# Second-block queries and keys projected with tokens on partitions and transposed afterwards, with the blocks in the order keys, values, queries, values

### Which function is being tuned?

```python
h = modulate_2(rms_norm_2(x, p['norm1']), sh1, sc1)
hc = modulate_2(rms_norm_2(xc, p['norm1']), csh1, csc1)
w_q, w_k, w_v = jnp.split(w_qkv, 3, axis=1)
q = rms_norm_2(split_heads(h @ w_q), q_gain)      # norm over the 64 numbers of a head
k = rms_norm_2(split_heads(h @ w_k), k_gain)
v = split_heads(h @ w_v)
kc = rms_norm_2(split_heads(hc @ w_k), k_gain)
vc = split_heads(hc @ w_v)
y = neighbourhood_attention(q, k, v, kc, vc, rpb) @ w_o
```

### What does the change do?

Keys and queries are made as the values are: a block of weights holds two of the eight contraction tiles by 512 features, the tokens are the stationary side, and a bank holds 128 tokens x 512 features (12 such units). The squares are summed along the free axis by VectorE, the unit is scaled out of its bank by VectorE into `rows_of`, TensorE turns it by four transposes, and ScalarE copies it with the gain into `keysT` or `querT`. The order of the weight blocks is 8 of keys, 4 of values, 8 of queries, 4 of values. The first four key blocks are run over twice, first for the context tokens and then for those of x. The sixteen sums of modulation blocks are done by the eleventh block.

```diff
-W_K2 = W_FF1 + 3 * FT
-W_Q2 = W_K2 + KT
-W_V2 = W_Q2 + KT
-W_OUT2 = W_V2 + KT
+W_QKV, N_QKV = W_FF1 + 3 * FT, 24
+W_K2, W_V2, W_Q2, W_V2B = W_QKV, W_QKV + 8, W_QKV + 12, W_QKV + 20
+W_OUT2 = W_QKV + N_QKV
+QKV_SUMS = [1, 1, 1, 1, 1, 2, 2, 2, 1, 2, 2] + 13 * [0]
+UNITS = 12
+SQUARED = {1: (0, 1), 4: (2, 3), 8: (4, 5), 9: (6, 7), 17: (8, 9), 21: (10, 11)}
+TURNED = {1: (0, 1), 4: (2,), 5: (3,), 8: (4,), 9: (5,), 10: (6,), 11: (7,), 17: (8,), 18: (9,), 20: (10,), 21: (11,)}
...
+        rows_of = work[:, 1024:3072].rearrange("p (b t) -> p b t", b=4)
...
+            def row_square(i):
+                b = wait_tile(act, ("qk", i))
+                if i >= 2:
+                    act.wait_ge(rows_summed, i - 1)
+                nc.scalar.activation(nsq[:, i % 2, :], b[:, :], ACT.Square).then_inc(row_sq, 1)
...
+            def head_copy(i):
+                b = wait_tile(act, ("qt", i))
...
+                nc.scalar.activation(dst, b[:, :].rearrange("p (f t) -> p f t", f=4), ACT.Copy,
+                                     scale=pc("na_k" if i < 8 else "na_q")).then_inc(head_ready, 1)
...
+            for s in range(N_QKV):
+                split_to(min(W_QKV + s + LEAD, W_OUT2 + 2))
+                for i in TURNED.get(s - 2, ()):
+                    head_copy(i)
+                if s in SQUARED:
+                    for i in SQUARED[s]:
+                        row_square(i)
+                    for i in SQUARED[s]:
+                        row_root(i)
...
+            def row_sums(i):
+                c0, c1 = STATS["qk", i]
+                dve.wait_ge(row_sq, i + 1)
+                nc.vector.tensor_reduce(stat[:, c0:c1], nsq[:, i % 2, :].rearrange("p (h d) -> p h d", d=NA_D), AX.X,
+                                        ADD).then_inc(rows_summed, 1)
+            def row_scale(i):
...
+                nc.vector.tensor_tensor(rows_of[:, i % 4, :].rearrange("p (h d) -> p h d", d=NA_D),
+                                        b[:, :].rearrange("p (h d) -> p h d", d=NA_D),
+                                        stat[:, c0:c1].unsqueeze(2).broadcast_to([P, 8, NA_D]), MUL).then_inc(row_scaled, 1)
+            for s in range(N_QKV):
+                split_to(min(W_QKV + s + LEAD, W_OUT2 + 2))
+                sum_mod_blocks(QKV_SUMS[s])
+                if s == 11:
+                    add_mod_biases(len(SUM_GROUPS))
+                if s in SQUARED:
+                    for i in SQUARED[s]:
+                        row_sums(i)
+                    for i in SQUARED[s]:
+                        row_scale(i)
...
-                for t in range(4 if i < 8 else 2):
-                    for e in range(2):
-                        ins = nc.tensor.matmul(b[e * NA_D:(e + 1) * NA_D, t * P:(t + 1) * P],
-                                               column(c0 + 2 * t + e, NA_D), ident, start=True, stop=True)
...
-                if j:
-                    i = j - 1
-                    pe.wait_ge(usq_ready, 8 + i + 1)
-                    sums(("qk", i), [[nsq[:, i % 2, t * P:(t + 1) * P]] for t in range(4 if i < 8 else 2)], cc("of_pair"))
-                if 1 < j < 16:
-                    spread_qk(j - 2)
...
+            def qkv_block(w, ts, part, release=True, after=None):
+                split_ready(w)
+                for e in range(2):
+                    k = 2 * part + e
+                    if after is not None:
+                        pe.wait_ge(hlo_ready, KT * after + k + 1)
+                    a = wtile(w, e * 512, 512)
+                    for n, (name, t) in enumerate(ts):
...
+                        ins = split3(bank[tiles[name][0]][:, :], h_hi[:, k, t * P:(t + 1) * P], h_lo[:, k, t * P:(t + 1) * P],
+                                     a[0], a[1], k == 0, k == KT - 1)
...
+            def turn_rows(s):
+                for i in TURNED.get(s, ()):
+                    pe.wait_ge(row_scaled, i + 1)
+                    b = write_tile(pe, ("qt", i))
+                    for f in range(4):
+                        ins = nc.tensor.transpose(b[:, f * P:(f + 1) * P], rows_of[:, i % 4, f * P:(f + 1) * P], ident)
+                    ins.then_inc(full_of(("qt", i)), 1)
...
+            qkv_block(W_K2, of_context, 0, release=False)
+            norm_sums(6)
+            qkv_block(W_K2 + 1, of_context, 1, release=False)
+            norm_spread(6)
+            qkv_block(W_K2 + 2, of_context, 2, release=False)
+            qkv_block(W_K2 + 3, of_context, 3, release=False)
+            for s in range(4):
+                qkv_block(W_K2 + s, of_target, s, after=6)
+                turn_rows(s)
+            for s in range(4, 8):
+                qkv_block(W_QKV + s, [(("qk", 4 + t), t) for t in range(4)], s - 4)
+                turn_rows(s)
+            for s in range(8, 12):
+                qkv_block(W_QKV + s, [(("v2", 0, t), t) for t in range(4)], s - 8)
+                turn_rows(s)
+            for s in range(12, 20):
+                half = (s - 12) // 4
+                qkv_block(W_QKV + s, [(("qk", 8 + 2 * half + t), 2 + t) for t in range(2)], s % 4)
+                turn_rows(s)
...
+            for s in range(20, N_QKV):
+                if s == 22:
+                    pe.wait_ge(head_ready, MLA_H + 10)
+                    scores("na", head_rows, 0)
+                qkv_block(W_QKV + s, [(("v2", 1, t), t) for t in range(4)], s - 20)
+                turn_rows(s)
```

More of the change, by code:

```diff
@@ L106, in ada_issue_table @@
     at[W_FF1 + 12] = 108
-    for j in range(16):
-        at[W_K2 + 4 + RING + j] = min(N_A, 132 + j)
+    for s in range(N_QKV):
+        at[W_QKV + 4 + RING + s] = min(N_A, 132 + sum(QKV_SUMS[:s]))
     return at
@@ L146 @@
     [(("norm", n), 2) for n in range(8)] + [("kv", 4), ("ql", 2), ("mq", 2 * MLA_H), ("mk", 4 * MLA_H), (("conf", 0), CG), (("conf", 1), CG)]
-    + [(("qk", j), 8 if j < 8 else 4) for j in range(16)])
+    + [(("qk", i), 8) for i in range(UNITS)])
 SQ_ORDER = (0, 1, 2, 5, 3, 4, 6, 7)
@@ L150 @@
                ("conf", 1),
-               ("norm", 4), ("norm", 6)] + [("qk", j) for j in range(16)] + [("norm", 7)])
+               ("norm", 4), ("norm", 6)] + [("qk", i) for i in range(UNITS)] + [("norm", 7)])
 def constant_table():
@@ L225, in program @@
         eps_q = sb("eps_q", [P, 1])
+        eps_h = sb("eps_h", [P, 1])
         warmed = sb("warmed", [P, 1])
@@ L325, in program @@
         usq_ready, unit_ready, head_ready = sem("unit_sq"), sem("unit_gained"), sem("head_ready")
+        row_sq, rows_summed, row_scaled = sem("row_unit_sq"), sem("row_unit_summed"), sem("row_unit_scaled")
         nmax_ready, exp_ready, rinv_ready, pT_ready, pv_done, o_copied, o_normed = (
@@ L361, in place_norm @@
             place_stat(("norm", n), 7)
-            place_tile(("inv", n), 4 if n == 1 else 5, (tmp_ready, KT * (n + 1)))
+            place_tile(("inv", n), {1: 4, 6: 6}.get(n, 5), (tmp_ready, KT * (n + 1)))
         def place_rows(g):
@@ L446, in program, with place_units, place_turned, place_values @@
         place_norm(6)
[L447 to L451, removed]
-            for t in range(4):
-                place_tile(("v2", half, t), ((6, 1, 2, 0), (3, 4, 5, 2))[half][t], (v_ready, 4 + 4 * half + t + 1),
-                           used(W_V2 + 4 * half + 3) if t == 3 else None)
+        def place_units(first, banks, w_last):
+            for n, b in enumerate(banks):
+                place_tile(("qk", first + n), b, (row_scaled, first + n + 1), used(w_last) if n == len(banks) - 1 else None)
+        def place_turned(first, banks):
+            for n, b in enumerate(banks):
+                place_tile(("qt", first + n), b, (head_ready, MLA_H + first + n + 1))
+        def place_values(half, w_last):
+            for t in range(4):
+                place_tile(("v2", half, t), (4, 5, 2, 3)[t], (v_ready, 4 + 4 * half + t + 1), used(w_last) if t == 3 else None)
+        place_units(0, (4, 5, 2, 3), W_K2 + 3)
+        place_turned(0, (4, 5, 2, 3))
+        place_units(4, (7, 0, 1, 6), W_K2 + 7)
+        place_turned(4, (7, 0, 1, 6))
+        place_values(0, W_V2 + 3)
+        place_units(8, (7, 0), W_Q2 + 3)
+        place_turned(8, (7, 0))
+        place_units(10, (1, 6), W_Q2 + 7)
+        place_turned(10, (1, 6))
+        place_values(1, W_V2B + 3)
         place_attention("na", NA_H, 16, 16)
@@ L561, in _ @@
             nc.gpsimd.memset(eps_q[:], QK * EPS).then_inc(const_ready, 1)
+            nc.gpsimd.memset(eps_h[:], NA_D * EPS).then_inc(const_ready, 1)
             def load_bias(h):
@@ L646, in warm @@
             def warm(func):
-                act.wait_ge(const_ready, 2)
+                act.wait_ge(const_ready, 3)
                 nc.scalar.activation(warmed[:], eps[:], func).then_inc(act_seq, 1)
@@ new lines, in row_root @@
+            def row_root(i):
+                c0, c1 = STATS["qk", i]
+                act.wait_ge(rows_summed, i + 1)
+                nc.scalar.activation(stat[:, c0:c1], stat[:, c0:c1], ACT.Sqrt, bias=(eps if i < 8 else eps_h)[:],
```

(74 more changed lines are left out.)

### What does the profiler show before the change?

One profiled execution on the slowest core, in us unless ns is written; L12 is line 12 of the kernel. 1 busy time (PEld: TensorE's weight loads), 2 busy tenths in 40 slices (PEclk: granted clock), 3 DMA queues, 4 the chain that ended last, 5 costly groups with the idle time before them and its releaser, 6 DMA issues.

```text
span 1116.7 us, 21196 instructions
## 1 busy us (share of the span) xinstructions
PE 1091.6 (98%) x8450; PEld 996.0 (89%) x8450; DVE 777.9 (70%) x1305; ACT 540.6 (48%) x928; POOL 118.6 (11%) x132
## 2 busy tenths in 40 slices
PE   6999999999999999999999999999999999999998
PEld 2889688999999899789999999989766789999998
DVE  2698776788788678666776765658348857666765
ACT  4642567544344575665444445323247645445542
POOL 1101004000000057210000001100421010000000
PEclk9999999999999999999999999999999999999999
DMA  9971373899898534467777765446721044545441
GB/s 358 411 294 62 126 246 116 302 356 332 332 347 328 204 147 175 151 227 301 265 279 274 288 226 165 158 138 203 168 82 41 5 149 151 186 173 205 165 174 38
DMA packets 68596, 232.95 MB, mean 209 GB/s; under 512 B 12144, under 2 KB 12432, under 8 KB 68144
## 3 DMA queue, kind: packets, MB, share of 16 engines
q1 hardware_dynamic: 62496, 227.27, 56.6%
q0 software_dynamic: 5888, 3.73, 1.6%
q10 hardware_dynamic: 144, 1.05, 0.3%
HBM read 230.91 MB, written 1.05 MB: 208 GB/s over the span
## 4 chain that ended last, share of the span: by engine, by line
PE 87%; DVE 6%; DMA 3%; issue 2%; ACT 1%; POOL 1%; SPq 0%; DVEq 0%; POOLq 0%; ACTq 0%
PE bank L1627 24%; PE bank L1628 24%; PE bank L1629 24%; PE bank L2128 2%; DMA w_raw<-weights 2%; PE bank L1654 2%; DMA a_raw<-ada 2%; PE bank L1789 2%; PE bank L1683 1%; DVE bank L1144 1%; PE bank L2177 1%; PE bank L1812 1%; PE bank L1675 1%; DVE w_lo L1030 1%; PE bank L1723 1%
## 5 line engine op out<-in xcount | busy, mean ns | idle before, releaser
L1627 PE MATMUL bank<-h_hi,w_hi 128*128 128x256 f32 (+1 forms) x1576 | 460.3, 292 | 4.5 <-DVE h_lo L1588 1.7
L1628 PE MATMUL bank<-h_lo,w_hi 128*128 128x256 f32 (+1 forms) x1576 | 453.9, 288 | 0.0
L1629 PE MATMUL bank<-h_hi,w_lo 128*128 128x256 f32 (+1 forms) x1576 | 453.9, 288 | 0.0
L1030 DVE TENSOR_TENSOR w_lo<-w_raw,w_hi 128x1024 fp32r<-128x1024 f32 x271 | 331.9, 1247 | 69.9 <-ACT w_hi L637 68.6
L1627 PEld LDWEIGHTS bank<-h_hi,w_hi 128*128 128x128 f32 x1576 | 302.0, 192 | 17.7 <-issue 11.0
L637 ACT CAST w_hi<-w_raw 128x1024 fp32r<-128x1024 f32 x271 | 277.3, 1045 | 66.6 <-PE bank L1629 54.4
L1628 PEld LDWEIGHTS bank<-h_lo,w_hi 128*128 128x128 f32 x1576 | 302.3, 192 | 3.1 <-issue 0.5
L1629 PEld LDWEIGHTS bank<-h_hi,w_lo 128*128 128x128 f32 x1576 | 302.2, 192 | 2.9
L1627 PE MATMUL bank<-g_hi,w_hi 128*128 128x256 f32 x544 | 153.8, 283 | 0.1
L1628 PE MATMUL bank<-g_lo,w_hi 128*128 128x256 f32 x544 | 152.8, 281 | 0.0
L1629 PE MATMUL bank<-g_hi,w_lo 128*128 128x256 f32 x544 | 152.7, 281 | 0.0
(11 more groups left out here) (170 smaller groups left out, 1186.8 us busy)
## 6 DMA issues: line engine op xcount, KB each, us to landing
w_raw<-weights SPq DMA_DIRECT2D x281, 512.0 KB, 4.7
a_raw<-ada SPq DMA_DIRECT2D x140, 512.0 KB, 5.4
vals<-ada SPq DMA_DIRECT2D x4, 512.0 KB, 8.7
a_raw<-rpb POOLq DMA_DIRECT2D x9, 224.0 KB, 17.7
bias<-rpb POOLq DMA_DIRECT2D x7, 224.0 KB, 8.1
xT<-xt SPq DMA_DIRECT2D x1, 1024.0 KB, 9.8
big<-ctx SPq DMA_DIRECT2D x1, 1024.0 KB, 13.5
big<-ctx ACTq DMA_DIRECT2D x1, 1024.0 KB, 7.9
```

The lines of the kernel that those rows point to most:

```text
L1030: nc.vector.tensor_tensor(w_lo[:, s, :], w_raw[:, s, :], w_hi[:, s, :].bitcast(fp), SUB)\
L1627: nc.tensor.matmul(out, a_hi, b_hi, start=start, stop=False)
L1628: nc.tensor.matmul(out, a_hi, b_lo, start=False, stop=False)
L1629: return nc.tensor.matmul(out, a_lo, b_hi, start=False, stop=stop)
```

### How fast was the old version?

| what | value |
|---|---|
| time, median of 3 runs (lowest to highest) | 1118.69 us (1117.82 to 1120.16) |
| the profiled execution: span | 1116.7 us |
| PE busy | 1091.6 us (98%) |
| VectorE busy | 777.9 us (70%) |
| ScalarE busy | 540.6 us (48%) |
| DMA, mean | 209 GB/s |
| chain that ended last: PE, DVE, DMA | 87%, 6%, 3% |
| sum of a modulation block on VectorE (L1070), mean of one | 1.24 us |
| one matmul of the keys' and queries' sums of squares (L1675), of their spreads (L2177), in the trace | 96 and 192 records |
| 128x512 copy or square from a bank on ScalarE (L1011, L1000), mean of one | 0.59 us |
| 128x512 product with a bank on VectorE (L1603, L1612), mean of one | 0.75 us, 0.69 us |

### What did the forecast say?

The prediction took TensorE to bound the stage: 27 and 5 us saved, 8 us of transposes added, sum -24 us, then 3 us of waiting given back, for 1098 us, range 1092 to 1104.

### Faster or slower?

Run time went down by 1.4%.

The changed kernel took 1102.24 us (median of 4 runs, 1101.77 to 1103.82), beside 1119.35 us for the kernel before (4 runs, 1117.82 to 1120.16). The ratio is 0.9856 with a 95% interval of 0.984 to 0.9871: 17.1 us less, inside the forecast range of 1092 to 1104, but 4 us above its likeliest case.

What follows compares the result with a forecast made beforehand.

Steps and rivals of the forecast that it cites:

- likeliest case: The whole changed kernel was predicted to take 1098 us, with 1092 to 1104 us as the range.
- the mechanism: While keys, queries and values are made, TensorE waits for almost nothing, so what it has to issue sets the time.
- Norm matmuls removed: Sums over partitions and spreads leave TensorE: 2.3 us a key tile, 1.1 us a query tile, together 27 us saved.
- Wider matmuls: 512-column matmuls replace 256-column ones: 0.36 us saved per query tile, 0.7 on each of three key tiles, 5 us.
- Transposes added: TensorE gains 12 groups of four transposes at no more than 0.66 us each, 8 us added.
- Waiting at the first turn: TensorE wants the first two units near 707, VectorE finishes them near 710: 3 us of waiting.
- No other wait in the stage: Later units have a whole block (5.2 us) or two before being turned, and attention biases load earlier: no wait expected.
- The way to a slower kernel that was named: VectorE falls behind and bias loads crowd query blocks: over 1 us at 24 blocks, 24 us or more, 1123 us; slower 0.03.

### Why was the prediction right, and where it was 4 us too low?

The forecast was 1098 us and the measured time 1102.24: the mechanism was right, one term was half its size, and one loss was not foreseen. **The main cause of the gain is that the short matmuls for the norm, 96 records of sums of squares and 192 of spreads, left TensorE, the engine that bounds the kernel.** In the trace before, a key tile took 7.48 us, of which 24 matmuls of 0.227 us are 5.45, and a query tile spent 1.10 us on its norm: 8 x 2.03 + 8 x 1.10 = 25 us. That they stood in TensorE's way was tried on the chip: issuing them twice in the kernel before lengthened the stretch from the first key matmul to attention by 19.4 us, and the kernel by 18 us (1137.93 against 1119.97).

Point by point:

- **Norm matmuls removed, forecast 27 us, measured 25.** The forecast took a 512-column matmul as 0.217 us, by counting 46 records in a window of 10 us; the starts give 0.227. Such a window counts every record that overlaps it: two of the 46 had begun before it, and 44 in 10 us are 0.227 us each. The Trainium skill, page "TensorE: Matmul & The Clock Gate", section "Wait — 56ns, not 53.3ns?", has 215.7 ns from start to start for 512 columns once warm and 426.7 ns cold. The cold figure agrees with the 0.43 us seen at half clock (718.63 to 719.06 in the changed kernel); at full clock these streams, each matmul with its own weight load, take 227 ns, and the measurement decides.
- **Wider matmuls, forecast 5 us, measured about 3.5.** Two query tiles took 5.94 us in 48 matmuls of 256 columns and now take 5.45 in 24 of 512: 0.49 us for each of four pairs, and the same is taken for each of the three key tiles that had been made in halves. The same 0.217 was the fault.
- **Transposes added, forecast 8 us at most, measured 5.7.** A turn of four costs 0.47 us in starts (5.92 us from turn to turn, less 5.45), 12 times. The 0.66 us of the forecast was a record's duration, which overlaps with what follows.
- **Waiting at the first turn, forecast 3 us, measured 6.2. This is the step that was mis-sized.** The first two units are turned behind two blocks for x. TensorE was forecast to come to that 20 us after the stage's start (its first key matmul) and came after 19.1. VectorE was forecast to have both units ready after 23 us; it had the first after 23.3 and the second after 24.2. That this is so near is partly luck: the forecast let the norm of x end where it ended before, 14.4 us into the stage, and it ended after 16.6, since TensorE's two steps of that norm now stood behind whole context blocks; but the work behind it, forecast at 9 us, took 7.6. TensorE waited 4.2 us and 0.3 more, started the next block 5 us late, and then ran six matmuls at the lower clock level (granted 0.50, 1.2 GHz) for another 1.2 us, a price that the forecast did not have at all. The cause is shown: with the turns of the first two units put two blocks later and those of the next two one block later (ScalarE's copies move with them), and nothing else changed, the wait and the half clock were gone and the kernel took 1095.3 us, 6.9 less. With two modulation sums of 1.14 us each taken away from ahead of those units in VectorE's order, the wait was 1.46 us and the kernel took 1099.6 us.
- **No other wait in the stage: right.** All later turns follow their block at once, and TensorE's list of waits has nothing for the bias loads. The way to a slower kernel that was named, a microsecond of waiting at each of 24 blocks, did not come about.
- **Not foreseen: 2.8 us in the feed-forward parts.** The change adds a one-element column `eps_h` in the middle of the array list, and all arrays behind it, among them the feed-forward's activations `g_hi` and `g_lo`, move by 32 bytes. Matmuls that stream these two then start 120.0 ns apart and not 118.3. Each feed-forward takes 0.9 to 1.0 us more, about 2.8 us for the three. With the column declared last the spacing and that loss went back, and the kernel took 1099.62 us, 2.6 less.

The terms in the stretch sum to -25 - 3.5 + 5.7 + 6.2 = -16.6 us, and the two profiled executions show -19.7 there. Of the missing 3 us, 1.8 are waits that TensorE had for VectorE's inverse roots and products before and no longer has. About 1.7 are half of the 3.4 us that the execution before spent at half clock beside the norm of x. The changed kernel's own profiled execution has no such stretch; of its three variants (later turns, later sums, column last) the latter two do, so that part is not the change's own. The version with later turns had neither the wait nor any half clock in the stretch, and it took 119.74 us there. That is 24.4 less than the 145.86 before once those 1.7 are taken off, where -25 - 3.5 + 5.7 - 1.8 is -24.6.

So the change's own terms, with the feed-forward's +2.8, add up to -15.6 us, and the medians show -17.1. The 1.5 us between them are not accounted for; seven runs of the kernel before spread over 5 us. Nor did the forecast reach its range by having each term right: it took 3.5 us too much for what was removed and widened, 2.3 us too much for the transposes, and missed 3.2 us of waiting and 2.8 us of layout. How much the order keys, values, queries, values gives by itself was not tried.

### What carries over to other kernels?

Where TensorE bounds a stage, count what it issues beside the products: here, moving a reduction over partitions to VectorE's free axis paid, even with transposes added, since VectorE (70% busy) and ScalarE (50%) had room. When such a chain crosses engines, set down for each hand-over when the producer is done in its own order and when the consumer asks: the place of the first turn alone was worth 6.9 us, by a few changed numbers in one table. Look also at what the change itself delays ahead of the chain: here the norm of x ended 2 us later. Put new small arrays behind the others, and compare stretches that the diff does not touch: 0.93 us in an untouched stage was the first sign of a loss of 2.6 us.

### What did the runs show of the hardware?

- Matmuls of 256 columns with streamed data at 217440 in the partition started 118.3 ns apart, at 217472 it was 120.0 ns, in three kernels each and to 0.1 ns. The stationary operands lay at the same addresses in all of them; other arrays behind the added column moved as well. What sets the difference is open.
- After a break of 4.2 us the granted clock fell to 0.50 (1.2 GHz) when TensorE had already begun again (716.7 to about 720.1), and so it did after 4.3 us with the column declared last. A break of 1.46 us with two turns behind it brought the same fall in another kernel, and with no break it stayed at 1.00. These are single executions: beside the norm of x the clock fell to 0.50 for 3.4 us, with no such break, in four of the six traces and not in the other two.
- Short matmuls are dear for what they compute. For the sums of squares of a key tile the kernel before issues four matmuls of two columns each, and the trace has two records for each of them. These eight records took 0.88 us of TensorE from their start to the next group, nearly as much as four matmuls of 512 columns (0.91 us).
